# The order of scores, page probabilities and small-unit values in the attention steps of a decoder trunk

## The diff under test

On TensorE the scores of the next large unit move ahead of the page probabilities, and the values of the small unit move behind these. In the first step of a pair the order stays as it was; in the last there are no scores to move. On VectorE the low part of the small unit's result moves behind the copy of the page probabilities and the normalising of this step's small unit.

```diff
@@ VectorE, a step of a pair
                     turned(u)
                     keys_out(r, d, 0)
                     if d > 0:
-                        low_output(u - 1)
                         page_probs_out(r, d - 1)
                     normalised(u + 1)
+                    if d > 0:
+                        low_output(u - 1)
                     if u + 2 < 2 * TB:
                         maxima(u + 2)
                     if d > 0:
@@ TensorE, a step of a pair
                     ropes(r, d)
                     turned(u)
                     keys(r, d, 0)
-                    if u > 0:
-                        weighed(u - 1)
-                        page_probs(r, d - 1)
                     if u + 2 < 2 * TB:
                         scores(u + 2)
                     if d > 0:
+                        page_probs(r, d - 1)
+                        weighed(u - 1)
                         page_values(r, d - 1)
                     keys(r, d, 1)
                     turned(u + 1)
```

## The program it belongs to

```python
def latent_scores(q_lat, q_rope, ckv, kr):
    s = jnp.einsum('nthc,nsc->nhts', q_lat, ckv) + jnp.einsum('nthr,nsr->nhts', q_rope, kr)
    return s.astype(F32) * MLA_SCALE
...
def mla_prompt_attend(q_lat, q_rope, ckv, kr):
    ...
    for i in range(T // Q_BLOCK):                     # 8 blocks of 128 queries
        lo, hi = i * Q_BLOCK, (i + 1) * Q_BLOCK
        s = latent_scores(q_lat[:, lo:hi], q_rope[:, lo:hi], ckv[:, :hi], kr[:, :hi])
        mask = jnp.arange(hi)[None, :] <= jnp.arange(lo, hi)[:, None]
        p = jax.nn.softmax(jnp.where(mask, s, NEG), axis=-1).astype(ckv.dtype)
        outs.append(jnp.einsum('nhts,nsc->nthc', p, ckv[:, :hi]))
...
def mla_sample_attend(q_lat, q_rope, ckv_new, kr_new, ckv_past, kr_past):
    s_past = latent_scores(q_lat, q_rope, ckv_past, kr_past)      # 32 pages of 128 per sequence
    s_new = latent_scores(q_lat, q_rope, ckv_new, kr_new)
    ...
    p = jax.nn.softmax(jnp.concatenate([s_past, s_new], axis=-1), axis=-1).astype(ckv_new.dtype)
    return (jnp.einsum('nhts,nsc->nthc', p[..., :P], ckv_past)
            + jnp.einsum('nhts,nsc->nthc', p[..., P:], ckv_new))
```

## The kernel as it stood

| | |
|---|---|
| median of 3 runs | 2983.54 us (2979.14 to 2983.81) |
| the profiled execution's own time | 2975.16 us |
| its span in the profile | 2973.5 us |
| granted TensorE clock, mean | 0.984 of full speed |
| PE busy | 2886.0 us (97%) |
| DVE busy | 1086.4 us (37%) |
| ACT busy | 639.4 us (22%) |
| POOL busy | 1037.5 us (35%) |
| PE busy from 1600 to 2200 us, where the pairs run | 93.84 to 96.25 us of each 100 |

### Its profile

How to read it: one execution, slowest core, us unless ns; L and a number is a source line. 1 busy time by engine, 2 the same in 40 slices (tenths; PEclk the granted TensorE clock), 3 DMA queues, 4 the chain that set the end, 5 groups by cost and what they waited for, 6 DMA issues and landing times.

```text
span 2973.5 us, 56358 instructions
## 1 busy us (share of the span) xinstructions
PE 2886.0 (97%) x21085; PEld 2681.2 (90%) x21085; DVE 1086.4 (37%) x2297; ACT 639.4 (22%) x1440; POOL 1037.5 (35%) x1060
## 2 busy tenths in 40 slices
PE   7999999999999999999998999999999999999999
PEld 5898998879999999999897787878789999999999
DVE  4767777331020020111445666666650110111103
ACT  5121221232101101001533333232351001000014
POOL 4000001354333333334752333333274334334344
PEclk8999999999999999999989999999999999999999
DMA  7311111553324311111132434333431111111112
GB/s 264 94 44 44 36 47 34 171 168 109 93 76 127 93 48 49 35 57 37 56 107 85 145 99 134 106 113 121 126 120 50 42 50 48 44 50 41 52 41 80
DMA packets 314745, 248.01 MB, mean 83 GB/s; under 512 B 19652, under 2 KB 299063, under 8 KB 313159
## 3 DMA queue, kind: packets, MB, share of 16 engines
q1 hardware_dynamic: 296578, 219.45, 24.0%
q10 hardware_dynamic: 9796, 17.81, 1.7%
q0 software_dynamic: 8192, 8.40, 1.0%
HBM read 222.87 MB, written 22.74 MB: 83 GB/s over the span
## 4 chain that ended last, share of the span: by engine, by line
PE 91%; ACT 2%; DVE 2%; SPq 2%; POOL 2%; issue 1%; DMA 1%; POOLq 0%; DVEq 0%; ACTq 0%
PE bank L2311 24%; PE bank L2313 23%; PE bank L2312 23%; PE bank L2797 2%; PE bank L2818 2%; PE bank L2916 2%; PE bank L2430 1%; PE bank L2839 1%; POOL hl L772 1%; PE bank L2579 1%; PE bank L2551 1%; PE bank L2904 1%; PE bank L2596 1%; SPq L525 1%; DVE keyt L2024 1%
## 5 line engine op out<-in xcount | busy, mean ns | idle before, releaser
L2311 PE MATMUL bank<-hh,whi 128*128 128x344 f32 (+1 forms) x3468 | 1140.1, 329 | 34.2 <-POOL hl L772 13.7
L2312 PE MATMUL bank<-hl,whi 128*128 128x344 f32 (+1 forms) x3468 | 1115.2, 322 | 0.0
L2313 PE MATMUL bank<-hh,wlo 128*128 128x344 f32 (+1 forms) x3468 | 1115.1, 322 | 0.0
L2311 PEld LDWEIGHTS bank<-hh,whi 128*128 128x128 f32 x3468 | 656.9, 189 | 73.9 <-issue 25.0
L2312 PEld LDWEIGHTS bank<-hl,whi 128*128 128x128 f32 x3468 | 656.9, 189 | 2.4 <-issue 1.0
L2313 PEld LDWEIGHTS bank<-hh,wlo 128*128 128x128 f32 x3468 | 657.0, 189 | 0.6
L741 POOL CAST whi<-wst 128x1024 fp32r<-128x1024 f32 (+4 forms) x222 | 180.2, 812 | 1021.1 <-PE bank L2313 716.6
L1893 DVE TENSOR_TENSOR atmp<-sil,bank 128x344 f32<-128x344 f32 x132 | 67.7, 513 | 938.5 <-PE bank L2313 924.4
L743 POOL TENSOR_TENSOR wlo<-wst,whi 128x1024 fp32r<-128x1024 f32 (+4 forms) x222 | 401.1, 1807 | 17.8
L2311 PE MATMUL bank<-ahi,whi 128*128 128x344 f32 x1056 | 338.7, 321 | 0.0
L2312 PE MATMUL bank<-alo,whi 128*128 128x344 f32 x1056 | 337.4, 320 | 0.0
(11 more groups left out here) (355 smaller groups left out, 3173.1 us busy)
## 6 DMA issues: line engine op xcount, KB each, us to landing
wst<-in_w_gu SPq DMA_DIRECT2D x88, 512.0 KB
adaw<-in_w_ada SPq DMA_DIRECT2D x40, 1024.0 KB, 5.3
pk<-in_cache_ckv SPq DMA_DIRECT2D x256, 128.0 KB, 2.4
wst<-in_w_in_even SPq DMA_DIRECT2D x28, 512.0 KB
wst<-in_w_down SPq DMA_DIRECT2D x32, 384.0 KB
wst<-in_w_down SPq DMA_DIRECT2D x32, 320.0 KB
adae<-in_w_ada SPq DMA_DIRECT2D x4, 2048.0 KB, 16.0
pr<-in_cache_krope POOLq DMA_DIRECT2D x256, 32.0 KB, 2.3
```

The lines of the kernel that those rows point to most:

```text
L2311: mm(out, wh_, xh_, start=start, stop=False)
L2312: mm(out, wh_, xl_, start=False, stop=False)
L2313: return mm(out, wl_, xh_, start=False, stop=stop)
```

## Measured

The kernel needs nearly the same time, 0.47% less.

The changed kernel took 2966.91 us (median of 4 runs, 2965.76 to 2971.82) beside 2983.68 us before (4 runs). The ratio is 0.9953, with a 95% interval from 0.9941 to 0.9965, so it is 10 to 18 us faster. Timed again in five runs beside 15 runs of the kernel before, it gave 2966.61 and 2980.03 us, ratio 0.9956 (0.9942 to 0.9970).

The account below looks back on a forecast made before the run. The prediction took TensorE's in-order stream, busy about 95% of the time in the four head pairs' attention, as the bound. 16 x 0.38 + 8 x 0.36 - 4 x 0.24 = 8.0 us gained gave 2976 us, 8 in 10 between 2970 and 2983.

Parts of the forecast that it names:

- the direction and the mechanism: Attention of four head pairs: next large unit's scores fill TensorE's wait for the key copy; 8.0 us gained, faster 0.61.
- the 24 waits: TensorE standing still ahead of the page probabilities' transposes, put in steps 1 to 7 of a pair: 10.3 us in all.
- the slip of VectorE's maxima: VectorE finds the large unit's maxima later; expected to be absorbed before the large unit is turned.
- The strongest case: Maxima's slip not absorbed: new wait of 0.6 us in 28 steps, about 2992 us; slower by over 0.2%: 0.10.
- the length of a step after: Middle step of a pair: page values at 1657.69 in place of 1658.07, 0.38 us gained.
- The least time from the probabilities' transposes to the page values: Attention step: page values no sooner than 0.83 us behind the probabilities, read from the step without scores.
- hold TensorE for 1.92 us: Middle step: time the large unit's scores occupy TensorE, from 1656.15 to the page values at 1658.07.
- steps 5 and 6: Steps of each pair where the small unit's values cost 0.02 of the gain, leaving 0.36 us a step.
- The last step loses: Step 7 of a pair, without scores: 0.9 us of values comes after the bank wait, 0.24 us lost.

## Looking back

### Why the gain was larger than predicted

**The main cause.** The gain comes from one wait of TensorE in the attention. A pair of heads is worked through in eight steps. In the first step (step 0) nothing changed. In steps 1 to 6 TensorE stood still for 0.2 to 0.65 us ahead of the transposes of the page probabilities, until VectorE had copied the page keys out of the shared bank: 24 waits over the four pairs, 10.3 us. These are gone. Four waits of 0.9 us are new, one in the last step of each pair (3.5 us). The attention of the second pair takes 93.39 us in place of 96.29, and the four pairs of the two profiled executions 11.5 us less. With only the scores moved ahead (and VectorE's new order) a pair took 94.87 us and the kernel 2974.14; with TensorE's order alone, VectorE's left as it was, 99.29 us and 2991.11, slower than the 2980.03 measured beside it for the kernel before; with VectorE's order alone 96.17 us. So of the 2.9 us the scores in the first gap give 1.3, VectorE's order by itself 0.1, and the small unit's values, moved into the trip of the probabilities over VectorE that the scores had covered before, the other 1.5. VectorE's order is also what keeps this trip short: without it the pair takes 5.9 us more.

**Right: the direction and the mechanism.** I had predicted that the scores would fill the wait for the key copy, that the values would lie inside the probabilities' trip through VectorE, and that the last step of a pair, with no scores, would lose. All three are in the trace. One reading was off: I had put the 24 waits in steps 1 to 7. They lie in steps 1 to 6. In step 7 eight records of values (records are the single matmuls that the profile lists) reached almost to the end of the key copy, and the profile shows no wait there. The sum treated that step by itself, so this costs it nothing.

**Right: the slip of VectorE's maxima is absorbed.** The strongest case that I had made for a slower kernel was that the large unit's later maxima would delay its turning. The waits of the turning matmuls on VectorE are 2.6 us in 4 places in both traces, and the steps of a pair became shorter by what was gained up to their page values.

**Wrong: the length of a step after.** I predicted 2976 us, 8 us less than the 2983.54 us before, and a range down to 2970; it came to 2966.91. I had put a middle step, from key transposes to page values, at 0.46 + 1.92 + 0.83 = 3.21 us; it took 0.38 + 1.83 + 0.76 = 2.97. The failed step is this sum: three of its terms were too large.

- The least time from the probabilities' transposes to the page values was taken as 0.83 us, from the last step of a pair. There VectorE was busy with the low part of a unit when the transposes were done. The change takes that out of the way, as its diff shows. With VectorE's order alone the trip in that step is 0.73 us, and with only the scores moved a middle step shows it bare at 0.70. In steps 3 and 4 the values, not the trip, set the 0.76: 0.22 for the transposes, 0.45 for four records of values, 0.09 on the way to the page values.
- The scores were taken to hold TensorE for 1.92 us, from their start to that of the page values. About 0.09 us of that belongs to the page values that followed them: up to the transposes it is 1.83. The way into the page values is already inside the 0.76, so my sum had counted the 0.09 on top.
- The scores start 0.38 us behind the key transposes, where the values started 0.46 behind them. No run shows why.

In steps 1 to 4 this makes 0.61 to 0.68 us gained in place of 0.38. In steps 5 and 6, where six records of values fill the trip to 1.09 and 0.98 us, 0.36 was predicted and 0.39 measured. The last step loses 0.41 us and not 0.24: 0.24 for the transposes, 0.99 for eight records and the way to the page values. A pair gains 2.90 us, not 2.00, and four pairs 11.6, not 8.0.

These terms are 3.6 us of a miss of 8.6 (2983.54 - 8.0 = 2975.5 against 2966.91). Another 3.5 us lie in the number that the gain was taken from: 2983.54 us was the median of three runs, and 15 later runs of the same kernel gave 2980.03 (2975.61 to 2984.46). Taken from 2983.54, the corrected sum gives about 2972 us, inside the stated range, so the mis-sized terms alone would not have brought the time below it; the high starting number has a part in that, and it is luck of the runs and no step of the prediction. The remaining 1.5 us are open.

These lengths are read from start to start, not from the ends of matmuls. The Trainium skill, in "Perfetto Trace Analysis", section "Tensor Engine Instruction (MATMUL, LD_WEIGHTS)", says that the profiler estimates the end of a TensorE instruction from its size plus a delay. The trace agrees: before, the waits ahead of the probabilities read 0.43 us in a middle step, counted from the modelled end of the values at 1655.55, but four records at 0.11 us hold the engine only up to about 1655.39, and 0.59 us of standing still were there to win. The same section says that VectorE takes its instructions strictly in order. The kernel with TensorE's order alone agrees: the copy of the probabilities, ready 0.42 us behind the transposes with both moves, started 1.37 us behind them, after the low part ahead of it in the list.

**Open.** The timed ratios give 14.0 and 13.1 us, the steps 11.6. The intervals of both timings (the wider one 8.9 to 17.3 us) hold that sum. The granted clock in stretches that the change does not touch differed between executions: 0.85 before and 0.82 after over the 100 us ahead of the pairs, worth about 3 of the 5.2 us lost there as an estimate from these two figures. The profiled executions show no gain outside the attention that would go with the change. What lies outside the four stretches took 2586.9 us in the kernel before, 2594.9 and 2590.2 in the two of the changed kernel, and 2589.6 to 2592.0 in the three with a part of the change. One execution each cannot settle 1.5 or 2.4 us, so the rest may be noise or a difference of clock.

### What to carry to other kernels

When an engine's wait is filled by moving work, write down what the moved work used to cover: here the scores covered a second round trip, and the change paid because other work of about that length (0.23 to 0.9 us against 0.7) was there to take its place, and because VectorE's list was reordered with TensorE's. A floor read from a step in which the partner engine is busy with something that the change moves is too high; subtract what moves. Where a step lacks the filler, keep the old order in it: the last step lost 0.41 us by the new one, and with TensorE's old order and VectorE's new one it took 10.46 us, 0.1 less than before. A kernel with TensorE's new order in steps 1 to 6 and the old one in step 7 would gain 0.5 us more a pair, as an estimate from 10.97 and 10.46; it was not run.

### What the runs showed of the hardware

- The round trip of two 128x128 transposes on TensorE, a copy of 128x64 by VectorE and the next matmul on TensorE took 0.70 us from start to start, of which the copy was 0.23. It was 0.73 where TensorE had stood idle ahead of the transposes.
- The lengths of the steps repeated to 0.06 us or better between pairs and executions, most of them to 0.02, step 0 of the first pair aside (12.36 to 12.79 us in two executions of the changed kernel), while whole executions of the same kernel spread over 5 to 9 us. A change of 0.1 us a step can be read from starts where the total cannot show it.
- In the changed kernel's profiled execution TensorE ran at the lower of its two clock levels (granted clock 0.50, 1.2 GHz) from 1600 to 1605 us, where the execution before had 1.00, and a 512-column matmul of the first scores followed the one ahead by 0.43 us and not 0.23. TensorE had stood idle for 3.8 us up to 1585.3, and the granted clock fell from 1.00 in 1580 to 1585 us to 0.51 in the next 5 us. It was 0.94 again in 1605 to 1610, after TensorE had been busy 5.00 us of each 5 since 1590.
